# Each later stage's first instructions on VectorE and TensorE are placed behind five more expert-row pairs

### Which function is being tuned?

```python
def hybrid_layer(x, ...):                       # 1024 prompt tokens and 64 sample tokens, D_MODEL 1024
    xn = rmsnorm(x, norm_mix)
    z = xn @ w_in                               # one projection for both mixers and the merge gates
    ...                                         # gated linear attention (o_a), windowed attention (o_b)
    merged = sigmoid(gate_a) * (o_a @ w_branch_a) + sigmoid(gate_b) * (o_b @ w_branch_b)
    h = x + merged @ w_out
    return h + peer_ffn(rmsnorm(h, norm_ffn), ...), ...

def peer_ffn(xn, w_q, keys1, keys2, u, v):      # 8 heads x 16 experts of 16384 for every token
    ...                                         # scores against the keys, two top-16 lists, top-16 of their sums
    act = gelu(einsum('pd,ped->pe', xb, take(u, ib)))
    return einsum('pe,ped->pd', gb * act, take(v, ib))
```

### What does the change do?

A new helper `behind_rows(first, ...)` wraps generators of one stage: a place before `first` stays; a later one becomes at least `first` + 16 us + a hundredth of its distance from `first`. So on VectorE and TensorE whatever the plan has in the first 16 us of a stage moves, in its old order and with nothing between, to 16 us after the start, behind the five slots planned there; what is planned later keeps its place. It is applied to projections 1 and 2, mix 3 and mix 6 (the first tile of a later phase), the sample stage, and feeds 1 to 3: eight starts. The programs of ScalarE, GpSimd and SyncE, which issues the stages' transfers, are unchanged.

```diff
--- before.py
+++ after.py
@@ -150,6 +150,16 @@
         return self.item0 + self.chunk_item[c + 1] - 1
 
 
+def behind_rows(first, *streams):
+
+    def placed(stream):
+        for place in stream:
+            lead = first + LEAD_US + 0.01 * (place - first)
+            yield max(place, lead) if place >= first else place
+
+    return [placed(stream) for stream in streams]
+
+
 def merged(*streams):
 
     waiting = []
@@ -171,6 +181,7 @@
 FEEDS = len(FEED_TILES)
 KEPT = FEEDS - 1
 SLOT_US = 2.90
+LEAD_US = 16.0
 MIX_US = 80.0
 SAMPLE_US = 150.0
 KEYS = WINDOW + STEPS
@@ -2290,11 +2301,16 @@
             dve.wait_ge(made, 5)
             streams = []
             for g, r in zip(spans, rooms):
-                streams += [project_norm_dve(dve, side, g, r), project_low_rows(dve, g, r), project_low(dve, g, r),
-                            project_decay_dve(dve, side, g, r)]
-            streams += [mix_dve(dve, side, t) for t in range(TILES)] + [sample_dve(dve, side)]
+                front = [project_norm_dve(dve, side, g, r), project_low_rows(dve, g, r), project_low(dve, g, r),
+                         project_decay_dve(dve, side, g, r)]
+                streams += behind_rows(x_at(g, 0) + 1.0, *front) if g.index else front
+            for t in range(TILES):
+                front = [mix_dve(dve, side, t)]
+                streams += behind_rows(mix(t, 0.0), *front) if t and mix_first(t) else front
+            streams += behind_rows(sample(0.0), sample_dve(dve, side))
             for g in range(FEEDS):
-                streams += [feed_merge(dve, side, g), feed_residual(dve, g), feed_norm_dve(dve, side, g)]
+                front = [feed_merge(dve, side, g), feed_residual(dve, g), feed_norm_dve(dve, side, g)]
+                streams += behind_rows(feed(g, br_at(g, 0)), *front) if g else front
             merged(*streams, expert_dve(dve, chain), finish_dve(dve, side))
 
         def turn_half(pe, out, source, rows):
@@ -2341,11 +2357,16 @@
             pe.wait_ge(made, 5)
             streams = []
             for g, r in zip(spans, rooms):
-                streams += [project_turn(pe, g, r), project_products(pe, g, r), project_decay(pe, g, r)]
+                front = [project_turn(pe, g, r), project_products(pe, g, r), project_decay(pe, g, r)]
+                streams += behind_rows(x_at(g, 0) + 1.0, *front) if g.index else front
             streams += [mix_turn(pe, t) for t in range(TILES) if kept(feed_of(t))]
-            streams += [mix_pe(pe, t) for t in range(TILES)] + [sample_pe(pe)]
+            for t in range(TILES):
+                front = [mix_pe(pe, t)]
+                streams += behind_rows(mix(t, 0.0), *front) if t and mix_first(t) else front
+            streams += behind_rows(sample(0.0), sample_pe(pe))
             for g in range(FEEDS):
-                streams += [feed_turn(pe, g), feed_branches(pe, g), feed_out(pe, g), feed_queries(pe, g), feed_scores(pe, g)]
+                front = [feed_turn(pe, g), feed_branches(pe, g), feed_out(pe, g), feed_queries(pe, g), feed_scores(pe, g)]
+                streams += behind_rows(feed(g, br_at(g, 0)), *front) if g else front
             merged(*streams, expert_turns(pe), expert_sums(pe))
```

### What does the profiler show before the change?

The page is one execution under the profiler, slowest core; times in us unless marked ns, Lnnn a source line. Parts: engine busy times, 40 slices in busy tenths (PEclk is TensorE's granted clock), DMA queues, the critical chain, the costliest instruction groups (busy, mean ns, idle before and its releaser), DMA issues.

```text
span 3959.5 us, 40033 instructions
## 1 busy us (share of the span) xinstructions
PE 3038.5 (77%) x14004; PEld 1671.9 (42%) x14004; DVE 2339.5 (59%) x5917; ACT 825.2 (21%) x1964; POOL 2197.6 (56%) x2188
## 2 busy tenths in 40 slices
PE   7998778699687798889857667788866666656667
PEld 7987567578443455467723222344410000000111
DVE  3333767666687555566658566456566666666540
ACT  5474401333254001242224100001100000000000
POOL 0000344355576555565557667566677777776775
PEclk9999799799787999899977776899977886787999
DMA  3535699899999999999999999999999999999999
GB/s 138 189 127 201 231 364 368 292 403 403 375 399 348 401 410 365 357 392 413 413 372 395 360 377 376 387 410 413 400 409 409 409 409 406 409 403 379 409 409 347
DMA packets 434609, 1433.14 MB, mean 362 GB/s; under 512 B 50664, under 2 KB 119848, under 8 KB 414040
## 3 DMA queue, kind: packets, MB, share of 16 engines
q0 software_dynamic: 313344, 1140.99, 73.7%
q1 hardware_dynamic: 121064, 289.60, 19.9%
HBM read 1375.43 MB, written 56.16 MB: 362 GB/s over the span
## 4 chain that ended last, share of the span: by engine, by line
PE 36%; DMA 30%; POOL 14%; DVE 8%; issue 7%; ACT 4%; SPq 2%; ACTq 0%; POOLq 0%; DVEq 0%; PEldq 0%
DMA e_v_rows<-in_v,e_expT 21%; PE e_o_ps L2334 7%; POOL e_v_rows L2032 7%; POOL e_u_rows L2022 6%; PE X L1899 5%; PE X L1864 4%; DVE e_u_rows L2250 3%; DMA e_u_rows<-in_u,e_expert 2%; PE X L924 2%; DMA jb_w<-in_w_big 2%; PE X L925 2%; PE X L926 2%; PE X L1881 2%; DMA n_st<-in_state 1%; PE e_o_ps L924 1%
## 5 line engine op out<-in xcount | busy, mean ns | idle before, releaser
L2022 POOL DMA_INDIRECT e_u_rows<-in_u,e_expert x1024 | 1051.1, 1026 | 1065.0 <-DVE e_dots L2250 423.3
L2334 PE MATMUL e_o_ps<-e_v_rows,e_zw 128*32 128x512 f32 x4352 | 1222.4, 760 | 534.4 <-DMA e_v_rows<-in_v,e_expT 522.2
L2032 POOL DMA_INDIRECT e_v_rows<-in_v,e_expT x1088 | 1082.3, 995 | 659.9 <-PE e_o_ps L2334 379.6
L2250 DVE CUSTOM_DVE_ANT_0 e_u_rows<-e_u_rows,X 128x1024 f32<-128x1024 f32 x690 | 838.9, 1216 | 406.5 <-DMA e_u_rows<-in_u,e_expert 274.9
L2334 PEld LDWEIGHTS e_o_ps<-e_v_rows,e_zw 128*32 128x32 f32 x4352 | 202.6, 123 | 1428.4 <-DMA e_v_rows<-in_v,e_expT 1092.1
L2250 DVE CUSTOM_DVE_ANT_0 e_u_rows<-e_u_rows,e_xn 128x1024 f32<-128x1024 f32 x398 | 484.2, 1218 | 133.8 <-DMA e_u_rows<-in_u,e_expert 133.4
L1864 PE MATMUL X<-m_hold,f_ring 128*128 128x384 f32 (+1 forms) x768 | 233.9, 462 | 37.8 <-DMA f_ring<-in_w_feed 31.2
L878 DVE TENSOR_TENSOR jb_wl<-jb_w,jb_wh 128x512 fp32r<-128x512 f32 (+1 forms) x200 | 131.9, 689 | 174.9 <-ACT jb_wh L794 174.6
L1899 PE MATMUL X<-m_hold,f_ring 128*128 128x384 f32 (+1 forms) x768 | 232.0, 456 | 0.7 <-issue 0.7
L924 PE MATMUL X<-jb_xh,jb_wh 128*128 128x384 f32 x544 | 193.1, 355 | 17.2 <-DVE jb_wl L878 17.0
L1864 PEld LDWEIGHTS X<-m_hold,f_ring 128*128 128x128 f32 x768 | 146.1, 194 | 130.2 <-DMA f_ring<-in_w_feed 31.7
(11 more groups left out here) (315 smaller groups left out, 4292.9 us busy)
## 6 DMA issues: line engine op xcount, KB each, us to landing
f_ring<-in_w_feed SPq DMA_DIRECT2D x60, 1024.0 KB
jb_w<-in_w_big SPq DMA_DIRECT2D x48, 1024.0 KB, 8.4
ja_w<-in_w_big SPq DMA_DIRECT2D x24, 1024.0 KB, 5.1
a_ring<-in_w_feed SPq DMA_DIRECT2D x20, 1024.0 KB
e_v_rows<-in_v,e_expT POOLq DMA_INDIRECT x1088, 10.6
e_u_rows<-in_u,e_expert POOLq DMA_INDIRECT x1024, 10.8
z_feat<-jb_stage SPq DMA_DIRECT2D x64, 192.0 KB, 6.8
e_sc<-scores SPq DMA_DIRECT2D x35, 256.0 KB, 6.2
```

The costliest lines, as they stand in the source:

```text
L2022: pool.indirect_dma_start(u_ring[:, count % U_RING, :], None, u_dram, bass.IndirectOffsetOnAxis(ap=index, axis=0)).then_inc(u_got[count % ...
L2032: pool.indirect_dma_start(v_ring[:, count % V_RING, :], None, v_dram, bass.IndirectOffsetOnAxis(ap=expT[:, t % 2, n:n + 1], axis=0)).then_ ...
L2250: dve.tensor_tensor_reduce(u_ring[:, count % U_RING, :], u_ring[:, count % U_RING, :], rows, 1.0, 0.0, ALU.mult, ALU.add, dots[:, t % 2, h ...
L2334: last = pe.matmul(o_ps[32 * j:32 * (j + 1), cols], zw[:, part % 2, j, hot_col:hot_col + 32], v_ring[:, (first + j) % V_RING, cols], start ...
```

### What were the times without the change?

| | |
|---|---|
| median of 3 runs | 3957.8 us (3951.35 to 3958.4) |
| the profiled execution's own time, its span | 3961.27 us, 3959.5 us |
| busy: PE, DVE, POOL, ACT | 3038.5, 2339.5, 2197.6, 825.2 us |
| DMA moved | 1433.14 MB, mean 362 GB/s over the span |
| DMA in the last quarter of the span, where only expert rows are left | mostly 409 GB/s in a fortieth of the span |
| chain that ended last | PE 36%, DMA 30%, POOL 14%, DVE 8%, issue 7% |

### What was expected?

Where the change acts, transfers were taken to bound the expert rows (409 GB/s, 2.56 us a pair). Of 13.4 to 25.6 us dry time, less some loss, 14 us was taken: 3957.8 - 14 = 3944 us, range 3918 to 3964 us.

### Did it help?

Run time went up by 0.75%.

The changed kernel takes 3983.7 us (median of 5 runs, 3982.05 to 3995.17) against 3957.8 us before: the ratio is 1.0075, 95% interval 1.006 to 1.009, so it is about 26 us slower. The profiled execution took 3995.17 us, with a span of 3993.4 us against 3959.5 us; its 34 us are the upper end of the scatter. In the changed kernel's listing the row reduce is L2261 and the row matmul L2350.

The account below looks back on a forecast made before the run.

Parts of the forecast that it names:

- what could be won: Just behind later stages' starts: only the time in which the transfer queues ran dry; 14 us was taken.
- the queues go on while VectorE stands: At stage starts: the two rings hold eight pairs, about 20 us of transfers, so much of VectorE's wait is covered already.
- four dry stretches: Behind the starts: DMA share short by 0.42, 0.04, 0.14 and 0.07 of 20 us, 13.4 us in all.
- the loss from the block: After a start, held instructions run with no rows filling waits between engines; some gain comes back as loss, no separate size.
- the rings should cover most of that: In the block of held instructions: the prefetched pairs should cover most of the loss from waits without rows.
- a gain of 13.4 to 25.6 us: Dry time behind the starts: 13.4 us by DMA share, 25.6 us by GB/s against 409, partly small packets that stay.
- five pairs go into each wait: At later stages' starts: 5 x 2.56 = 12.8 us of transfers go into VectorE's waits of up to 28.2 us.
- The named way to the other side: If stages set the pace up to the scores, three starts lose 38 us, 3996 us; slower by over 0.2% had chance 0.15.

### Why was the prediction wrong?

**The forecast was 3944 us, 14 us faster; it became about 26 us slower, 3983.7 us, outside the range.** The stages (projections, mixers or "mix", a sample stage and feeds) and the expert rows share VectorE and TensorE. The main cause: at a stage's start these engines now work off no expert rows for longer than the rows fetched ahead can bridge, so the transfer queues ran dry. A row pair is one gather of u rows and one of v rows, about 1.05 MB; two rings of eight buffers hold up to eight landed pairs, and GpSimd can issue the next gather only when VectorE or TensorE has worked off a row. In the two profiles the part of the span that transfers did not fill grew by 38 us (245 to 283 us) at about the same transfer time (3714 and 3710 us). Before, VectorE works off a row as soon as a stage's first load is there, in a gap of the stage's own chain, and gathers start again while the rest of the loads land. With the change, five pairs are worked off ahead of the stage, at the pace of their gathers, and then the stage's first instructions stand together in a block without rows. At the start of mix 3 VectorE takes no row for 33.6 us instead of 22.3 us, GpSimd stands 23.6 us instead of 13.6 us for a free buffer, and the queues fall to 46 GB/s for 10 us. With the block alone, no rows in front and the stages starting within about 3 us of their time, VectorE was without a row for 29 to 36 us at all eight starts (14 to 30 us before), GpSimd stood 25.0 us at mix 3, and the kernel took 3979.3 us, 22 us more than the kernel before.

**Right: what could be won was small.** The prediction said that the queues go on while VectorE stands, since the rings hold about 20 us of transfers. They did: at mix 3, before the change, the DMA share (the mean busy share of the 16 DMA engines) was 1.08 from 1040 to 1060 us, where VectorE worked 5.48 us of 20. But of the 13.4 us that were counted as what could be won, in four dry stretches, little came. The one at the sample stage's start, 2.8 us, was filled (share 0.86 before, 1.05 and 1.04 after, at the same place of the stage). The largest, 8.4 us from 720 to 740 us, became worse (share 0.58 to 0.28); VectorE had not been standing there but had worked 19.62 us of 20. The one from 1060 to 1080 us became worse too (0.96 to 0.64). The one at 2440 us was read as a stage's start and is the end of the sample stage; it moved along as it was (0.81 and 0.84).

**Wrong, the step that failed: the loss from the block was put below the gain.** The held instructions run in a block whose waits between engines no rows fill, and the prediction said that "the rings should cover most of that": of a gain of 13.4 to 25.6 us it kept 14. The block alone, with nothing to win or lose in front of it, cost 22 us (3979.3 us, ratio 1.006). The rings were counted twice: they cover the start's wait, and when it ends their gathers have landed and no new one can be issued, so they cannot cover the block as well. With only two pairs in front and a block of 6 us of the plan the kernel still took 3975.3 us (1.0045).

**Wrong as well: five pairs go into each wait.** Their 12.8 us of transfers were meant to fit into waits of up to 28.2 us. VectorE's waits for first loads became shorter, as meant (21.68 to 11.58 us at mix 3), but the stages' first matmuls, or at the projections VectorE's first instruction, came later: by 12.4 us at mix 3, 14.1 at projection 2, 14.9 at mix 6, 15.3 at feed 3, 19.6 at feed 2. In these waits the queues were busy already (share 1.08 at mix 3), so there was no room for more transfers; VectorE's waits for gathered rows went from 408.3 to 464.2 us. At feed 2 and projection 2 the rows held the engine beyond the wait: at projection 2 the tokens were there at 1657.4 us, and VectorE came to them at 1672.4 us. With the pairs in front and the block dissolved over the next 80 us of the plan, the kernel was no faster than with the change (3990.7 us, 1.0083).

**The named way to the other side was near, for part of the loss.** It said that if stages set the pace, pairs in front only delay them, 38 us at three starts. It did not have the block. Six starts were late by 5 to 20 us each, and catching up left about 33 us of 82 in the profiled execution. With the change at mix 3, mix 6 and the sample stage alone the time was 3965.5 us (1.0025), with it at the projections and feeds alone 3979.8 us (1.0053): it is a sum over the starts.

**Later loads are a part, not the main one.** The last constant that mix 3 loads was issued at 1050.0 us before and took 6.3 us to land; after, it was issued at 1057.3 us and took 12.4 us. That fits what the Trainium skill says in "DMA: Bandwidth & Descriptors", section "Queues, rings and completion order": each DMA engine takes packets from the queues that have work in turn, so a load shares it with the gathers. But most of the loss came from the projections and feeds (22.7 us with the change there alone), and at two of these five starts, feed 2 and projection 2, the loads take no longer than before (25.5 and 25.6 us for the slowest gates, 19.0 and 18.8 us for the slowest rows). ScalarE's order, left as it was, is not the cause: moved along, the kernel took 3985.3 us (1.006).

**Open:** how much of the 26 us belongs to the pairs in front and how much to the block. The block alone lost 22 us and the pairs in front without a block 33 us, so the parts do not add up; and the run without a block also thinned the rows of the following 64 us of the plan.

### What carries over to other kernels?

A wait of one engine is room for more work only if what that work needs is idle as well: read the transfer share inside the wait, not behind it. Don't gather a stage's first steps into a block: work that is prefetched into a ring and stands between them keeps the ring turning. Leaving some of it directly behind the first instruction that can run is what these rows suggest; no run here tests that by itself. A ring that already covers a wait cannot be counted on again for the stretch behind it.

### What did the runs show of the hardware?

Two things had not been expected. Issuing a load can itself take long: at mix 3 SyncE spent 10.98 us on the two loads of `kk` (the keys) before and 13.44 us after, which delayed the issue of all that follows. And TensorE's clock stayed low for longer: with the change the granted clock was 0.50, 1.2 GHz, from 1060 to 1080 us, after TensorE had done nothing from 1050 to 1060 us and worked 1.33 us in the next 10 us. Before, it had done nothing from 1040 to 1050 us and worked 3.98 us in the next 10, at 0.50, and from 1060 to 1070 us the clock was 0.84. The 32 score matmuls of mix 3 had a median of 631 ns against 480 ns. SyncE's issues of these loads, before and then after (start us, duration us):

```profile
1037.33 10.98 SPq L994 DMA_DIRECT2D kk<-z_kT  x2
1048.36 0.59 SPq L1022 DMA_DIRECT2D mask<-in_mask  x1
```

```profile
1038.44 13.44 SPq L1005 DMA_DIRECT2D kk<-z_kT  x2
1051.93 1.28 SPq L1033 DMA_DIRECT2D mask<-in_mask  x1
```
